# The last expert's rows added in PSUM by a selecting matmul, with the last residual in the same block

## The diff under test

The two blocks become one. The indirect adds stop at the last but one expert, and the eight loads of `ff` wait for that add. VectorE makes a one-hot matrix `hot` from the last expert's token numbers. The last expert's weighted rows stay in SBUF as a rounded high and low part. For each token tile TensorE puts `ff` into PSUM by a plain fp32 product with the identity (two matmuls of 512 columns) and adds the last expert's rows by `hot` (four fp32r matmuls of 512 columns). ScalarE squares from PSUM, GpSimd takes the inverse root tile by tile, VectorE scales from PSUM and adds, and the store follows. Four pairs of PSUM banks are used in turn. A constant `lane` of 128 columns is added to the packed constants.

```diff
-def chosen_experts(core, m):
+def chosen_experts_and_residual(core, m):
 ...
+    ff = [raw[4 + i // 2][:, i % 2 * D:(i % 2 + 1) * D] for i in range(NT)]
+    work, junk = (x, sg), h
+    pair = lambda i: 2 * (i % 4)
 ...
         def _(sp):
 ...
-            sp.wait_ge(h_loaded, 16 * NT)
-            sp.wait_ge(rows_loaded, 16 * 3)
+            sp.wait_ge(added, 16 * last)
+            for i in range(NT):
+                if i % 2 == 0:
+                    sp.wait_ge(low_made, 2 * (len(slabs) - RAW + 4 + i // 2 + 1))
+                sp.dma_start(ff[i], m["ff"][i]).then_inc(ff_loaded[i], 16)
+            for i in range(NT):
+                sp.wait_ge(ready, i + 1)
+                sp.dma_start(out[i], h_last[i]).then_inc(stored, 16)
+            sp.wait_ge(stored, 16 * NT)
 ...
         def _(g):
 ...
-            for e in range(NE - 3, NE):
+            for e in range(NE - 3, last):
                 add(e)
-            g.wait_ge(added, 16 * NE)
+            c = Chain(g, pool_steps)
+            for i in range(NT):
+                g.wait_ge(squared, i + 1)
+                inverse_root(c, g, core, rs[:, i:i + 1], ss[:, i:i + 1], 1.0 / D, RMS2_EPS).then_inc(rooted, 1)
 ...
             down(last)
+
+            def old_rows(i):
+                pe.wait_ge(ff_loaded[i], 16)
+                if i == 0:
+                    pe.wait_ge(x_low, NE)
+                if i == 3:
+                    pe.wait_ge(y_low, 1)
+                if i >= 4:
+                    pe.wait_ge(taken, i - 3)
+                for c in range(2):
+                    pe.matmul(ps[:, pair(i) + c, :], core.col("ident"), ff[i][:, c * HALF:(c + 1) * HALF],
+                              start=True, stop=False, skip_group_check=True)
+
+            def last_rows(i):
+                for c in range(2):
+                    for part in last_y:
+                        t = pe.matmul(ps[:, pair(i) + c, :], rounded(hot[:, i, :]),
+                                      rounded(part[:, c * HALF:(c + 1) * HALF]), start=False,
+                                      stop=part is last_y[1], skip_group_check=True)
+                t.then_inc(joined, 1)
+
+            old_rows(0)
+            pe.wait_ge(hot_made, 1)
+            pe.wait_ge(y_low, 1)
+            last_rows(0)
+            for i in range(1, NT):
+                old_rows(i)
+                last_rows(i)
 ...
-            weigh(last)
+            a.wait_ge(used, len(slabs))
+            a.activation(rounded(last_y[0]), flat2(ps, 6), ACT.Copy, scale=m["ec_weight"][:, last:NE]).then_inc(y_high, 1)
+            a.wait_ge(h_turned, NE)
+            for i in range(NT):
+                a.wait_ge(joined, i + 1)
+                if i:
+                    a.wait_ge(squared, i)
+                a.activation(junk, flat2(ps, pair(i)), ACT.Square, accum_out=ss[:, i:i + 1]).then_inc(squared, 1)
 ...
             split("down", last, range(NDN - 1, NDN))
-
-
-def last_residual(core, m):
 ...
+            c = Chain(v, hot_steps)
+            c.step(v.tensor_copy(last_token, token[:, last:NE]))
+            c.step(v.tensor_scalar(shifted, core.col("block0", 0, NT), -float(P), last_token, ALU.mult, ALU.add))
+            v.tensor_tensor(rounded(hot), core.col("lane").unsqueeze(1).to_broadcast([P, NT, P]),
+                            shifted.unsqueeze(2).to_broadcast([P, NT, P]), ALU.is_equal).then_inc(hot_made, 1)
+            v.wait_ge(rows_loaded, 16 * 3)
             c.step(v.tensor_tensor(g2, g2, b2, ALU.add))
             c.step(v.tensor_tensor(g2, g2, post, ALU.mult))
+            v.wait_ge(y_high, 1)
+            v.scalar_tensor_tensor(rounded(last_y[1]), flat2(ps, 6), m["ec_weight"][:, last:NE], plain(last_y[0]),
+                                   ALU.mult, ALU.subtract).then_inc(y_low, 1)
+            v.wait_ge(h_loaded, 16 * NT)
+            v.wait_ge(h_turned, NE)
+            c = Chain(v, steps)
             for i in range(NT):
                 v.wait_ge(rooted, i + 1)
-                v.wait_ge(loaded[i], 16)
-                v.scalar_tensor_tensor(ff[i], ff[i], rs[:, i:i + 1], g2, ALU.mult, ALU.mult).then_inc(scaled, 1)
-                v.wait_ge(scaled, i + 1)
-                v.tensor_tensor(h[i], h[i], ff[i], ALU.add).then_inc(ready, 1)
+                v.scalar_tensor_tensor(work[i % 2], flat2(ps, pair(i)), rs[:, i:i + 1], g2,
+                                       ALU.mult, ALU.mult).then_inc(taken, 1)
+                v.wait_ge(taken, i + 1)
+                v.tensor_tensor(h_last[i], h_last[i], work[i % 2], ALU.add).then_inc(ready, 1)
```

More of the change, by code:

```diff
@@ L70, in _columns @@
         ("lams", 4 * HD2), ("c", 8), ("c_ctx", 8), ("zeros", 32),
-        ("eps_rms", 1), ("eps_ln", 1), ("conv2", 12), ("flip", 128), ("pick16", 16),
+        ("eps_rms", 1), ("eps_ln", 1), ("conv2", 12), ("flip", 128), ("pick16", 16), ("lane", 128),
     ):
@@ L3201, in chosen_experts @@
     xT, hT = ((take(ND, P), take(ND, P)) for _ in range(2))
+    hot, last_y = take(NT, P), [take(D) for _ in range(2)]
+    (hot_steps, hot_made, y_high, y_low, joined, squared, rooted, taken, ready, stored, steps, pool_steps) = map(sem, (
+        "hot_steps", "hot", "y_high", "y_low", "joined", "squared", "rooted", "taken", "ready", "stored",
+        "steps", "pool_steps"))
+    ff_loaded = [sem(f"ff{i}") for i in range(NT)]
+    at = m["small"]
+    last_token, shifted, ss, rs = take(1), take(NT), take(NT), take(NT)
+    (g2, b2, post), h_last = m["end_rows"], m["h_last"]
+    ff = [raw[4 + i // 2][:, i % 2 * D:(i % 2 + 1) * D] for i in range(NT)]
+    work, junk = (x, sg), h
+    out = core.out.rearrange("o (i p) d -> (o i) p d", p=P)
+    pair = lambda i: 2 * (i % 4)
     token = m["ec_token"]
@@ L3668, in build @@
         m["end_rows"] = [core.place(x, D) for x in (at(11264), at(4096), at(5120))]
+        m["small"] = at(10240)
         with ExitStack() as kind:
             core.open_upper(kind, "upper_split_experts", F32R, middle)
[L3671 to L3674, removed]
+            run(chosen_experts_and_residual, m)
 def columns(a, n):
@@ L3698, in constants @@
     c["block0"][:] = np.arange(NBLK + 1)
+    c["lane"][:] = part[None, :]
     c["token"][:] = np.arange(NT)[None, :] * P + part[:, None]
```

## The program it belongs to

```python
def ec_moe(x_tok, w_router, w_gate, w_up, w_down):
    ...
    y = jnp.einsum('becf,efd->becd', jax.nn.silu(hg) * hu, w_down) * g[..., None].astype(xs.dtype)
    return jax.vmap(lambda ix, val: jnp.zeros((t, D_MODEL), val.dtype)
                    .at[ix.reshape(-1)].add(val.reshape(-1, D_MODEL)))(idx, y)

def second_block(...):
    ...
        ff = ec_moe(xn, w_router[layer], w_gate[layer], w_up[layer], w_down[layer])
        h = h + g2 * rmsnorm(ff, norm_post_ffn[layer])
    return h
```

## The kernel as it stood

| | before |
|---|---|
| median of 3 runs | 3113.89 us (3112.61 to 3114.5) |
| the profiled execution, its own time / span | 3111.86 us / 3110.2 us |
| PE, DVE, ACT, POOL busy, share of the span | 92%, 67%, 51%, 16% |
| 3055.00 to 3067.69: granted clock, DMA rate | 1.00, 43 GB/s |
| 3067.69 to 3078.64: granted clock, DMA rate | 0.69, 48 GB/s |
| 3078.64 to 3110.20: granted clock, DMA rate | 0.50, 266 GB/s |

### One profiled run, no edit

How to read it: one execution, slowest core, us unless ns; L and a number is a source line. 1 busy time by engine, 2 the same in 40 slices (tenths; PEclk the granted TensorE clock), 3 DMA queues, 4 the chain that set the end, 5 groups by cost and what they waited for, 6 DMA issues and landing times. The chain is left out here.

```text
span 3110.2 us, 38447 instructions
## 1 busy us (share of the span) xinstructions
PE 2858.3 (92%) x14048; PEld 2285.7 (73%) x14048; DVE 2087.4 (67%) x2195; ACT 1578.9 (51%) x1938; POOL 483.1 (16%) x486
## 2 busy tenths in 40 slices
PE   7998999999989899999997799989999489999994
PEld 5883566788868688888886678877777368888883
DVE  6997454333337698888885733327766679999995
ACT  4112565432221387877865521125653168778883
POOL 0005400000000011111112312019443000000001
PEclk9999999999999999999998899998999789999997
DMA  7112423642336567995125421100005669999996
GB/s 269 47 34 81 130 68 93 186 169 95 120 130 225 211 240 299 417 362 216 58 83 194 136 68 48 48 14 28 1 1 205 237 264 409 404 403 400 396 382 226
DMA packets 144712, 575.13 MB, mean 185 GB/s; under 512 B 18536, under 2 KB 41856, under 8 KB 104640
## 3 DMA queue, kind: packets, MB, share of 16 engines
q1 hardware_dynamic: 116560, 485.99, 41.3%
q0 software_dynamic: 15840, 57.68, 5.8%
q10 hardware_dynamic: 12176, 29.63, 2.7%
HBM read 584.92 MB, written 82.69 MB: 215 GB/s over the span
## 5 line engine op out<-in xcount | busy, mean ns | idle before, releaser
L2010 DVE TENSOR_TENSOR upper_split<-arena,upper_split 128x2048 fp32r<-128x2048 f32 x185 | 412.9, 2286 | 66.3 <-ACT upper_split L1956 64.4
L3372 DVE TENSOR_TENSOR upper_split_experts<-arena,upper_split_experts 128x1024 fp32r<-128x1024 f32 x288 | 337.6, 1221 | 33.5 <-ACT upper_split_experts L3323 33.3
L1956 ACT ACTIVATE upper_split<-arena 128x2048 fp32r<-128x2048 f32 x184 | 339.5, 1913 | 6.8 <-PE banks L177 3.0
L3323 ACT ACTIVATE upper_split_experts<-arena 128x1024 fp32r<-128x1024 f32 x288 | 288.5, 1053 | 84.0 <-PE banks L177 84.0
L175 PE MATMUL banks<-upper_split_experts 128*128 128x512 f32 x768 | 303.4, 395 | 6.1 <-DVE upper_split_experts L3372 3.6
L175 PE MATMUL banks<-upper_split 128*128 128x512 f32 x744 | 296.4, 398 | 4.5 <-PEq L1603 2.1
L177 PE MATMUL banks<-upper_split_experts 128*128 128x512 f32 x768 | 300.4, 391 | 0.0
L176 PE MATMUL banks<-upper_split_experts 128*128 128x512 f32 x768 | 300.2, 391 | 0.0
L177 PE MATMUL banks<-upper_split 128*128 128x512 f32 x744 | 291.4, 392 | 0.0
L176 PE MATMUL banks<-upper_split 128*128 128x512 f32 x744 | 290.3, 390 | 0.0
L175 PE MATMUL banks<-upper_split_xn 128*128 128x512 f32 (+1 forms) x448 | 169.3, 378 | 7.7 <-DVE upper_split_xn L2483 7.7
(11 more groups left out here) (476 smaller groups left out, 6278.3 us busy)
## 6 DMA issues: line engine op xcount, KB each, us to landing
arena<-in_exp_up_k SPq DMA_DIRECT2D x124, 1024.0 KB
arena<-in_gate_up SPq DMA_DIRECT2D x96, 1024.0 KB, 9.1
arena<-in_exp_down_k SPq DMA_DIRECT2D x62, 1024.0 KB
arena<-in_down SPq DMA_DIRECT2D x48, 1024.0 KB, 8.1
upper_middle<-in_gate_up SPq DMA_DIRECT2D x32, 1024.0 KB, 8.4
upper_middle<-in_down SPq DMA_DIRECT2D x16, 1024.0 KB, 8.3
y<-arena POOLq DMA_DIRECT2D x31, 512.0 KB, 3.0
arena<-in_merge_w SPq DMA_DIRECT2D x8, 1536.0 KB, 10.9
```

Of the source, the lines that this page charges most:

```text
L1956: a.activation(rounded(high[s]), raw[s], ACT.Copy).then_inc(high_made[up], 1)
L2010: v.tensor_tensor(rounded(low[s]), raw[s], plain(high[s]), ALU.subtract).then_inc(low_made[up], 1)
L3323: a.activation(rounded(high[n % RING][:, half]), raw[n % RAW][:, half], ACT.Copy).then_inc(high_made, 1)
L3372: v.tensor_tensor(rounded(low[n % RING][:, half]), raw[n % RAW][:, half], plain(high[n % RING][:, half]), ALU.subtract).then_inc(low_made, 1)
```

## Forecast, written ahead of the run

VectorE or GpSimd was taken to pace the tiles; at 2.8 us each the last scaling starts at 3093.5, plus 2.5 and 3.4 gives 3099.4, 10.8 us less than 3110.2. Predicted 3103 us, range 3098.5 to 3108.5.

## Measured

Change in run time: -0.3%.

The changed kernel took 3101.66 us (median of 6 runs, 3100.02 to 3105.29), beside 3112.95 us for the kernel before (6 runs, 3106.1 to 3114.5): 11.3 us less, ratio 0.997 with a 95% interval of 0.9959 to 0.998. The profiled execution took 3104.61 us with a span of 3102.7 us.

What follows compares the result with a forecast made beforehand.

Steps and rivals of the forecast that it cites:

- The way to the first tile: From last weighting through low part, fp32r matmuls, square and root: VectorE's first scaling comes about 10.9 us sooner.
- When the sums are loaded: Previous add lands about 9 us after issue at 3054.99; sums start loading near 3064, first there near 3068.
- TensorE's price a tile: Two fp32 matmuls of 0.43 and four of 0.23: 1.8 us, 3.6 at half clock; TensorE runs ahead.
- What paces the tiles: In the eight final tiles, VectorE at 2.5 us a tile or GpSimd's roots at up to 3.0; 2.8 taken.
- the last tile and its store: After the last scaling starts at 3093.5: 2.5 us for the tile and 3.4 for the store, ending at 3099.4.
- The other side: Half clock and doubled fp32 matmul price: TensorE needs 5.2 us a tile, about 3121 us; chance of slower 0.04.

## Review

### Why the prediction was right in its sum and wrong in what paces the tiles

**The main cause.** The kernel is 11.3 us faster because the last expert's rows no longer go through HBM before the sums are read. Before, the last weighting, an indirect add, its landing, the end of a block and the load of the sums followed one another, and VectorE's first scaling came 17.12 us after that weighting began; now it comes after 6.19 us. With the blocks merged and the sums loaded behind the add as before, the kernel took 3109.86 us beside 3111.06, no measurable difference. In the traces the end, from the last weighting on, shrinks by 11.66 us: 2.2 by the merging, 5.0 by the selecting product with the loads still held back until the experts' last product is done, and 4.4 by loading ahead. Of the 5.0, 3.2 lie ahead of the first scaling and 1.8 in the tiles, which go 2.73 us apart instead of 2.99. The selecting product is what makes the last one possible: only sums that wait for no more than the last but one expert can be loaded under the last expert's product.

**The way to the first tile: right.** The forecast added a weighting of 1.1 us, a low part of 1.3, a selecting product near 1.2, a square of 1.5 and a root of 1.1, and so put the first scaling 6.2 us after the start of the weighting, 10.9 sooner than before. Measured: 6.19, and 10.93 sooner, with each of the five steps within 0.2 us of its term.

**When the sums are loaded: the size was off, without effect.** The forecast took 9 us from the issue of an add to the loads behind it, as with the last add before. After the change it is 6.25 us (3059.15 to 3065.40), and with the last add put back inside the merged block 6.03. The 9.10 us of the kernel before held about 3 us of leaving one block and entering the next. Since TensorE is at the last expert until 3071.65, the loads had room in either case.

**TensorE's price a tile: wrong, half of the identity product was left out.** The forecast gave 1.8 us a tile, with 0.43 us for a plain fp32 matmul of 512 columns, and concluded that TensorE runs ahead. The row that it read counted instructions, and a plain fp32 product is two of them: 0.86 us a product at full clock, 1.72 for the two of a tile, beside 0.23 for each fp32r matmul. A tile costs 1.72 + 0.93 = 2.65 us, TensorE never gets ahead, and each square from the second on waits about 1.5 us for it. The Trainium skill, "FP8 and Floating Point Precision", section TensorE Precision Notes, says that true FP32 takes four passes through the array; the trace agrees, with 0.86 us beside 0.23 for the rounded form, a ratio of 3.7.

**What paces the tiles: wrong engine, right size.** The forecast named VectorE at 2.5 us or GpSimd's single roots at up to 3.0, and took 2.8. Measured is 2.73 on average: TensorE's 2.65 up to the seventh tile, and then one root that an addition held up. Without the identity product the scalings come 2.46 us apart and the end 1.96 us nearer. That the sum came out was luck here: the wrong price (0.85 us a tile too low) was hidden under a pace taken from other engines, which happened to lie near the true one. The forecast's 5.9 us for the last tile and its store was 5.57. GpSimd does not need 3.0 here: with the scaling reading from PSUM a root's two operations mostly take 0.2 and 0.55 us, and only an addition on VectorE that reads both inputs from SBUF holds them up (1.49 us in the seventh tile's root). With the sums in SBUF, in the kernel with the add put back, they take 1.3 and 1.5 us, and the tiles go 2.99 us apart.

**The other side: half of it came true, without the loss.** The way to a slower kernel was a plain fp32 matmul of twice the price at half the clock, 5.2 us a tile (5.3 by its own terms). The price did double, but the granted clock stayed at 1.00 from the experts' product through the tiles. TensorE had no wait longer than 0.97 us there. When the loads were held back until the experts' last product was done, it stood for 3.7 us, the granted clock was 0.58 in the next stretch, and the first identity product took 3.30 us.

### What to carry to other kernels

Where a result goes out by a slow add to HBM only to be read back at once, keep the last contribution on the chip and join it to the earlier sums there: that takes the add's landing off the end and lets the earlier sums be loaded under the last product. Price a matmul by the start-to-start time of whole products, and count how many instructions the trace shows for one call in the source. When a stage is moved to another engine, add up each engine's time a tile anew: here the joined stage is paced by the identity product, 1.72 of TensorE's 2.65 us a tile. No cheaper way to bring the sums into PSUM was tried.

### What the runs showed of the hardware

GpSimd is held up by VectorE according to where VectorE's inputs lie. With the last add put back and the sums in SBUF, a one-column multiply of a root took 1.29 us (3083.55 to 3084.84) beside a scaling with both tensor inputs in SBUF, and ended 0.05 us after that scaling. In the changed kernel, beside a scaling with one tensor input in PSUM (3081.30 to 3082.58), it took 0.19 us:

```profile
3081.30 1.28 DVE L3478 SCALAR_TENSOR_TENSOR arena<-banks,arena 128x1024 f32<-128x1024 f32 x1 [0.71 <-POOL arena L190]
...
3082.29 0.19 POOL L189 TENSOR_SCALAR arena<-arena 128x1 f32<-128x1 f32 x1 [1.03 <-ACT arena L3419]
```

The Trainium skill, "SBUF — State Buffer", section Who interferes with whom, says that a VectorE instruction with two SBUF inputs contends with a GpSimd one that reads SBUF, and one with at most one SBUF input, outside the two-port modes, does not; these traces agree.

Holding the loads back until the experts' last product was done cost more than their wait, through TensorE's clock. TensorE stood for 3.7 us, and its granted clock was then 0.58 and 0.75 in the first tile's two products: 1.9 us of the 4.4 came from these (3.30 us beside 1.72, and 1.27 beside 0.93).
